# Expert results kept by slot in DRAM and gathered into the residual in SBUF, in place of adding each job's rows in DRAM

**Profile.** The page is one execution under the profiler, slowest core; times in us unless marked ns, Lnnn a source line. Parts: engine busy times, 40 slices in busy tenths (PEclk is TensorE's granted clock), DMA queues, the critical chain, the costliest instruction groups (busy, mean ns, idle before and its releaser), DMA issues.

```text
span 1329.4 us, 16619 instructions
## 1 busy us (share of the span) xinstructions
PE 1203.7 (91%) x6153; PEld 860.0 (65%) x6153; DVE 761.4 (57%) x991; ACT 649.1 (49%) x810; POOL 102.3 (8%) x114
## 2 busy tenths in 40 slices
PE   9999999999999999977777777767799999999998
PEld 8888999988888678422222222222278888888886
DVE  6876655568969979100000000000079999999998
ACT  6676444456758767100000000000078888878886
POOL 1010000000230050200000110000030002001300
PEclk9999999999999989999999899999999999999999
DMA  9944543643656897999999999999999999999990
GB/s 340 381 177 149 190 159 127 237 143 127 254 207 269 323 339 304 340 407 417 410 405 414 382 408 414 412 416 398 418 382 412 415 399 395 409 416 386 415 392 32
DMA packets 118958, 432.67 MB, mean 325 GB/s; under 512 B 7084, under 2 KB 15040, under 8 KB 108144
## 3 DMA queue, kind: packets, MB, share of 16 engines
q1 hardware_dynamic: 115408, 422.82, 81.3%
q0 software_dynamic: 3488, 9.01, 2.9%
HBM read 424.63 MB, written 8.93 MB: 326 GB/s over the span
## 4 chain that ended last, share of the span: by engine, by line
PE 61%; SPq 17%; DMA 14%; DVE 4%; issue 2%; ACT 1%; POOL 0%; DVEq 0%; ACTq 0%; POOLq 0%
SPq L659 15%; PE psum L904 12%; PE psum L899 12%; PE psum L900 12%; DMA raw_ring<-in_moe_w_down 6%; PE psum L893 6%; PE psum L895 5%; PE psum L894 5%; DMA raw_ring<-in_moe_w_up 4%; PE psum L1573 3%; DVE w_lo L462 2%; DMA raw_ring<-in_moe_w_gate 2%; SPq L623 1%; PE psum L1569 1%; PE psum L1533 1%
## 5 line engine op out<-in xcount | busy, mean ns | idle before, releaser
L462 DVE TENSOR_TENSOR w_lo<-raw_ring,w_hi 128x1024 fp32r<-128x1024 f32 x338 | 397.3, 1221 | 41.9 <-ACT w_hi L457 31.6
L457 ACT ACTIVATE w_hi<-raw_ring 128x1024 fp32r<-128x1024 f32 x339 | 356.1, 1061 | 112.9 <-PE psum L904 88.8
L1573 PE MATMUL psum<-raw_ring,xg_full 128*64 128x512 f32 x896 | 208.8, 611 | 68.9 <-DMA raw_ring<-in_moe_w_up 35.2
L1573 PEld LDWEIGHTS psum<-raw_ring,xg_full 128*64 128x64 f32 x896 | 69.3, 140 | 204.0 <-issue 184.1
L444 DVE TENSOR_TENSOR w_lo<-raw_ring,w_hi 128x1024 fp32r<-128x1024 f32 x124 | 151.7, 1231 | 70.6 <-ACT w_hi L436 69.7
L899 PE MATMUL psum<-w_hi,xg_hi 128*128 128x512 f32 x448 | 177.5, 396 | 4.1 <-ACT w_hi L457 4.0
L2746 DVE TENSOR_TENSOR moe_h<-moe_silu,psum 128x1024 f32<-128x1024 f32 (+1 forms) x24 | 42.4, 1768 | 239.6 <-PE psum L1573 223.4
L900 PE MATMUL psum<-w_hi,xg_lo 128*128 128x512 f32 x448 | 176.1, 393 | 0.0
L436 ACT ACTIVATE w_hi<-raw_ring 128x1024 fp32r<-128x1024 f32 x124 | 130.5, 1059 | 90.8 <-PE psum L895 66.8
L904 PE MATMUL psum<-w_lo,xg_hi 128*128 128x512 f32 x448 | 140.7, 395 | 6.1 <-DVE w_lo L462 6.1
L1569 PE MATMUL psum<-raw_ring,moe_hT_full 128*64 128x512 f32 x448 | 102.7, 597 | 35.9 <-DMA raw_ring<-in_moe_w_down 35.9
(11 more groups left out here) (345 smaller groups left out, 1693.5 us busy)
## 6 DMA issues: line engine op xcount, KB each, us to landing
raw_ring<-in_moe_w_gate SPq DMA_DIRECT2D x28, 2048.0 KB, 21.2
raw_ring<-in_moe_w_up SPq DMA_DIRECT2D x28, 2048.0 KB, 21.4
raw_ring<-in_moe_w_down SPq DMA_DIRECT2D x28, 2048.0 KB, 19.1
raw_ring<-in_moe_w_gate SPq DMA_DIRECT2D x56, 1024.0 KB, 18.6
raw_ring<-in_moe_w_up SPq DMA_DIRECT2D x56, 1024.0 KB, 18.5
raw_ring<-in_moe_w_down SPq DMA_DIRECT2D x56, 1024.0 KB, 20.2
raw_ring<-in_ffn_w_gate SPq DMA_DIRECT2D x5, 2048.0 KB, 11.0
raw_ring<-in_ffn_w_up SPq DMA_DIRECT2D x5, 2048.0 KB, 11.0
```

What stands on the lines that cost most here:

```text
L457: act.activation(wh[:, v % SPLITS, :], moe_raw(i, q), ACT.Copy).then_inc(hi_ready, 1)
L462: dve.tensor_tensor(wl[:, v % SPLITS, :], moe_raw(i, q), wh[:, v % SPLITS, :].bitcast(F32), ALU.subtract).then_inc(lo_ready, 1)
L1573: mm = pe.matmul(ps[rows, b, :], xg_full[:, k, rows], weights, start=k == 0, stop=k == KD - 1)
```

**Timings so far.**

| | before |
|---|---|
| time, median of 3 | 1330.13 us |
| the profiled execution, its own time | 1331.16 us |
| its span in the profile | 1329.4 us |
| PE, DVE, ACT, POOL busy | 91%, 57%, 49%, 8% |
| granted TensorE clock, mean | 0.991 of full speed |
| DMA moved | 432.67 MB, mean 325 GB/s |
| software queue (GpSimd's) | 9.01 MB, 2.9% of the 16 engines' span |
| sync queue | 422.82 MB, 81.3% of the 16 engines' span |
| HBM written | 8.93 MB |
| adds into `row_sums` | 10 indirect DMAs, first issued at 540.6 us, last at 1217.1 us, median 9.6 us to landing |

**Reference program.**

```python
def moe_swiglu(h, router_w, wg, wu, wd):
    logits = jnp.einsum('bsd,de->bse', h, router_w, preferred_element_type=jnp.float32)
    top_val, top_idx = lax.top_k(logits, TOP_K)
    gates = jax.nn.softmax(top_val, axis=-1)
    gate = jnp.einsum('bske,bsk->bse', jax.nn.one_hot(top_idx, N_EXPERTS, dtype=jnp.float32), gates).astype(h.dtype)
    out = jnp.zeros_like(h)
    for e in range(N_EXPERTS):
        out = out + gate[..., e:e + 1] * swiglu(h, wg[e], wu[e], wd[e])
    return out
...
            x = x + jnp.concatenate([c_out, d_out], axis=-1) @ w_out_cd[i]
            x = x + moe_swiglu(rms_norm(x, norm_ffn[layer]), router_w[i], moe_w_gate[i], moe_w_up[i], moe_w_down[i])
```

**Change tried.** The DRAM tensor `row_sums` (384 rows) is replaced by `expert_results`, with one row for each slot of each job (128 x 11 rows of 4 KB). GpSimd fills it with zeros by 11 DMAs from a small zeroed tile, issued after the first layer's attention; ScalarE waits for them late in the first part of the second layer's input projection, since the zeroed tile's place is used again later. Each job but the last then stores its 128 scaled rows by one plain DMA into its own slots, in place of two indirect adds. During the last job, when all these stores have landed, GpSimd issues four indirect gathers of 128 rows each (two token tiles x two experts a token) that add into the residual in SBUF; the second two wait for the first two. The store of the residual into `row_sums`, its read back, the tables of home rows and their copies are gone. `expert_results` rows of a token in the last job's expert are still zero. The activations' region stays at the same SBUF address (the offset grows by the 64 bytes of the two small tiles removed ahead of it).

```diff
--- before.py
+++ after.py
@@ -76,10 +76,8 @@
 C_ID, C_IOTA, C_UP, C_ONE = 0, 128, 256, 384
 C_COS, C_SIN, C_LT = 512, 640, 768
 C_TOK = C_LT + 64
-C_SPARE = C_TOK + 2
-C_QUAD = C_SPARE + 1
-C_AWAY = C_QUAD + 1
-C_COLS = C_AWAY + 2
+C_QUAD = C_TOK + 2
+C_COLS = C_QUAD + 1
 QUADS, QROWS = 4, 32
 QD = D // QUADS
 EMPTY = 1024
...
@@ -221,14 +215,12 @@
         small = keep("small", [352])
         meta = keep("meta", [16], I32)
         slot_row = keep("slot_row", [QUADS], I32)
-        home_row = keep("home_row", [2], I32)
-        spare = keep("spare", [1])
         msk = keep("masks", [M_COLS], BF16)
         rope_t = keep("rope_tables", [4, TT, HD])
         rowpar = keep("row_params", [512])
         row_scale = at("row_scale", [2, SEQ], F32, place[0])
         ws_t = keep("gmlp_wT", [GG, P])
-        R0 = place[0] + PHASE + 224
+        R0 = place[0] + PHASE + 288
         act_hi = at("act_hi", [KD, SEQ], F32R, R0)
         act_lo = at("act_lo", [KD, SEQ], F32R, R0 + 8192)
         ffn_hi = at("ffn_in_hi", [KD, SEQ], F32R, R0 + FFN_PHASE)
@@ -298,15 +290,15 @@
         pick_t = at("pick_T", [TT, P], F32R, R1 + 21504)
         rt = at("routing", [520], F32, R1 + 22528)
         count_t = at("count_tables", [2, P], BF16, R1 + 24608)
+        nothing = at("nothing", [QD], F32, R1 + 24576)
         sel_b = at("selected", [TT, NE], BF16, R1 + 25120)
         slot_fill = at("slot_fill", [JCOLS, 2], F32, R1 + 25152)
         slot_quads = at("slot_quarters", [JCOLS, QUADS], I32, R1 + 25248)
-        homes = at("home_rows", [2, JCOLS], I32, R1 + 25440)
         table_row = at("table_row", [2 * TT], I32, R1 + 25536)
 
         x_rows = nc.dram_tensor("x_quarter_rows", (SEQ * QUADS, QD), F32, kind="Internal").ap()
         slots = nc.dram_tensor("slot_table", (P * JCOLS, 2), F32, kind="Internal").ap()
-        sums = nc.dram_tensor("row_sums", (SEQ + P, D), F32, kind="Internal").ap()
+        results = nc.dram_tensor("expert_results", (P * JCOLS, D), F32, kind="Internal").ap()
 
         ps = ctx.enter_context(nc.psum_tensor("psum", [P, 8, 512], F32))
 
@@ -343,7 +335,7 @@
         k0_roped, k1_roped = sem("k0_roped"), sem("k1_roped")
         gv_ms, gv_std, gv_rstd, gv_ready = sem("gv_ms"), sem("gv_std"), sem("gv_rstd"), sem("gv_ready")
         masks_loaded, x_rows_stored, x_rows_gathered = sem("masks_loaded"), sem("x_rows_stored"), sem("x_rows_gathered")
-        slot_row_ready, home_ready, srow_ready = sem("slot_row_ready"), sem("home_row_ready"), sem("slot_token_ready")
+        slot_row_ready, srow_ready = sem("slot_row_ready"), sem("slot_token_ready")
         slots_filled, slots_indexed, slots_written = sem("slots_filled"), sem("slots_indexed"), sem("slots_written")
         tables_loaded, tables_ready, xg_turned = sem("tables_loaded"), sem("tables_ready"), sem("xg_T_ready")
         xs_rows_ready, raw_ready = sem("xs_rows_ready"), sem("raw_T_ready")
@@ -375,8 +367,8 @@
         pair_hT_act, pair_hT_dve = sem("pair_hT_copied_act"), sem("pair_hT_copied_dve")
         last_done, last_added = sem("last_done"), sem("last_added")
         last_hi, last_lo = sem("last_hi"), sem("last_lo")
-        sums_begun, rows_summed, sums_free, sums_loaded = (
-            sem("row_sums_begun"), sem("rows_summed"), sem("row_sums_free"), sem("row_sums_loaded"))
+        results_cleared, y_stored, results_added = sem("results_cleared"), sem("y_stored"), sem("results_added")
+        nothing_ready = sem("nothing_ready")
         gate_row_ready, pickT_ready, zeroed = sem("gate_row_ready"), sem("pickT_ready"), sem("zeroed")
         out_stored = sem("out_stored")
 
@@ -611,8 +603,6 @@
             def job_loads(e, j, static_first, begin=0, stop=JOB_TILES):
 
                 for i in range(begin, stop):
-                    if static_first and i == RING:
-                        store_rows()
                     if static_first and i < RING:
                         sp.wait_ge(lo_ready, tile_last[T_MOE - RING + i] + 1)
                     else:
@@ -658,12 +648,6 @@
                             ks = slice(half * k, half * k + k)
                             sp.dma_start(dst[:, ks, :], src[:, ks, :]).then_inc(
                                 (pair_first_halves(j, v)[0], slot_loaded[slot])[half], 16)
-
-            def store_rows():
-
-                sp.wait_ge(res_added, 12)
-                sp.dma_start(sums[0:SEQ, :].rearrange("(t p) d -> p t d", p=P), xres[:, :, :]).then_inc(sums_begun, 16)
-                sp.dma_start(sums[SEQ:SEQ + P, :], xres[:, 0, :]).then_inc(sums_begun, 16)
 
             for t, (src, nrow, ncol) in enumerate(tiles):
                 if t >= RING:
@@ -710,8 +694,6 @@
             sp.wait_ge(lo_ready, later * JOB_UNITS + (U_MOE + (2 * RING + 1) * (TILE // UNIT)))
             sp.dma_start(raw[0:1, 0, 0:P], const_f32[0:1, 0:P]).then_inc(slot_loaded[0], 16)
 
-            sp.wait_ge(sums_free, later + (1 + PAIRS))
-            sp.dma_start(xres[:, :, :], sums[0:SEQ, :].rearrange("(t p) d -> p t d", p=P)).then_inc(sums_loaded, 16)
             for n in range(2 * TT):
                 half, t = divmod(n, TT)
                 cs = slice(half * 512, half * 512 + 512)
@@ -767,6 +749,13 @@
             pool.wait_ge(q_roped, 1)
             pool.wait_ge(k_roped, 1)
             rope_tables(B_MQ, B_MK)
+            pool.wait_ge(pT_done, 8)
+            pool.memset(nothing[:, :], 0.0).then_inc(nothing_ready, 1)
+            pool.wait_ge(nothing_ready, 1)
+            by_slot = results.rearrange("(p j) d -> p j d", j=JCOLS)
+            for j in range(JCOLS):
+                pool.dma_start(by_slot[:, j, :].rearrange("p (a f) -> p a f", a=QUADS),
+                               nothing[:, :].unsqueeze(1).broadcast_to([P, QUADS, QD])).then_inc(results_cleared, 16)
             for m in range(4):
                 tt, h0, ns = C_ITEMS[m]
                 keys = c_keys(m)
@@ -791,6 +780,7 @@
 
             pool.wait_ge(ct_lo, 7)
             pool.wait_ge(o_ready, C_PAIRS)
+            pool.wait_ge(results_cleared, 16 * JCOLS)
             pool.memset(rt[:, T_GSLOT:T_GSLOT + 1], 0.0).then_inc(zeroed, 1)
             pool.tensor_copy(count_t[:, :, :],
                              cst[:, C_UP:C_UP + 2 * P].rearrange("p (n f) -> p n f", n=2)).then_inc(count_ready, 1)
@@ -833,20 +823,17 @@
                         in_offset=bass.IndirectOffsetOnAxis(ap=slot_row[:, a:a + 1], axis=0),
                         bounds_check=SEQ * QUADS - 1, oob_is_err=False).then_inc(x_rows_gathered, 16)
 
-            def add_rows(n):
+            def add_results(n):
 
                 pool.indirect_dma_start(
-                    out=sums[:, :], out_offset=bass.IndirectOffsetOnAxis(ap=home_row[:, n:n + 1], axis=0),
-                    in_=y[:, :], in_offset=None, bounds_check=SEQ + P - 1, oob_is_err=True,
-                    compute_op=ALU.add).then_inc(rows_summed, 16)
-
-            pool.wait_ge(sums_begun, 32)
-            pool.memset(spare[:, 0:1], 0.0).then_inc(sums_free, 1)
+                    out=xres[:, n // 2, :], out_offset=None, in_=results[:, :],
+                    in_offset=bass.IndirectOffsetOnAxis(ap=table_row[:, n:n + 1], axis=0),
+                    bounds_check=P * JCOLS - 1, oob_is_err=True, compute_op=ALU.add).then_inc(results_added, 16)
+
             write_slots()
             load_slots()
             pool.wait_ge(tables_ready, 1)
             pool.tensor_copy(rt[:, T_GSLOT:T_GSLOT + 1], rt[:, T_SGATE:T_SGATE + 1]).then_inc(gate_row_ready, 1)
-            pool.tensor_copy(home_row[:, :], homes[:, :, 0:1].rearrange("p h j -> p (h j)")).then_inc(home_ready, 1)
             pool.tensor_copy(slot_row[:, :], slot_quads[:, 1, :]).then_inc(slot_row_ready, 1)
             pool.wait_ge(x_rows_stored, 16 * TT)
             pool.wait_ge(slot_row_ready, 1)
@@ -856,19 +843,9 @@
             with pool.Fori(1, jobs) as j:
                 one = pool.snap(pool.to_reg(j))
                 pool.wait_ge(zeroed, 1)
-                pool.wait_ge(home_ready, one)
                 pool.wait_ge(y_act, one)
-                add_rows(0)
-                added_half = pool.snap(pool.to_reg(32 * j - 16))
-                pool.wait_ge(zeroed, 1)
-                pool.wait_ge(rows_summed, added_half)
-                add_rows(1)
+                pool.dma_start(by_slot[:, bass.ds(j - 1, 1), :].rearrange("p j d -> p (j d)"), y[:, :]).then_inc(y_stored, 16)
                 pool.tensor_copy(rt[:, T_GSLOT:T_GSLOT + 1], rt[:, bass.ds(j + T_SGATE, 1)]).then_inc(gate_row_ready, 1)
-                added = pool.snap(pool.to_reg(32 * j))
-                pool.wait_ge(zeroed, 1)
-                pool.wait_ge(rows_summed, added)
-                pool.memset(spare[:, 0:1], 0.0).then_inc(sums_free, 1)
-                pool.tensor_copy(home_row[:, :], homes[:, :, bass.ds(j, 1)].rearrange("p h j -> p (h j)")).then_inc(home_ready, 1)
                 halves = pool.snap(pool.to_reg(2 * j))
                 pool.wait_ge(zeroed, 1)
                 pool.wait_ge(xg_turned, halves)
```

(23 more changed lines are left out.)

**Forecast.** The prediction took the weight stream to bound the two paired jobs and TensorE to bound the kernel elsewhere around the change. Savings of 4 + 3 + 1 = 8 us gave a forecast of 1322.3 us, range 1317.5 to 1328.5.

**Outcome.** New time over old: 0.9927, so faster.

The changed kernel takes 1320.66 us, the median of four runs (1320.38 to 1320.95), against 1330.2 us before: a ratio of 0.9927, 95% interval 0.9914 to 0.9940, so 9.5 us or 0.7% faster. The spans of the two profiled executions differ by 10.7 us (1329.4 and 1318.7).

What follows compares the result with a forecast made beforehand.

Steps and rivals of the forecast that it cites:

- What sets the time: From about 560 to 970 us, the two paired jobs, the weight stream at 411 GB/s is the limit; elsewhere around the change TensorE.
- The rival: waits: Raised for the plain-writes run: the chained software DMAs themselves hold something up, so no more than 1 us faster; no chance given.
- The rival: the clock: Raised for the plain-writes run: TensorE's half clock in 489 to 497 and 964 to 970 us, some 3 us; no chance given.
- job 0's adds: From 540 to 560 us 2.2 MB of stream is missing, 5.4 us, but TensorE stayed busy; counted as 4 us saved in all.
- job 1's adds: In two windows from 740 us 0.67 MB of stream is missing, 1.6 us; with fewer written bytes, about 3 us saved.
- job 2's adds: Where the single experts begin with an almost empty ring, TensorE lost 1.4 us in that window; counted as 1 us saved.
- The adding gathers in the last job: Four gathers cost the engines some 10 us, but the stream thins out over 20 us before TensorE's last tile; no cost.
- The zero fill: 5.8 MB of zeros go out in the first layer's FFN, where the DMA engines are about half idle, and cost nothing.
- The end after the last matmul: Matmul, scaling, addition and store at the kernel's end stay as they are.

**Why the prediction was right, and which of its terms were not.**

**What sets the time.** It was said that the weight stream bounds the paired jobs and TensorE the rest, so that only DMA work taken out of the stream-bound part pays. That held. The stretches with the first pair, the second pair and the first single expert became 3.4, 3.4 and 2.8 us shorter, 9.6 us together, and the time fell by 9.5 us (1330.2 to 1320.66 us). The second single expert and the stretch from there to the end took 117.5 and 124.6 us before, 117.5 and 124.7 after, with their adds gone too.

**The main cause.** An indirect DMA that adds into DRAM takes the DMA engines about twice the time of its bytes, and this came out of the weight stream. With the ten adds turned into plain writes of the same rows, in the same chain of waits, the kernel took 1324.68 us against 1330.99 us on the same chip (interval of the ratio 0.9935 to 0.9968), and the three stretches 5.7 us less than before (1.0, 2.3 and 2.4). The other way round, with the changed kernel's one plain store a job turned into one add, they took 2.9 us more, half as much for half as many adds. The second 0.52 MB a job is the next part: with the rows stored twice by plain DMAs the three stretches took 541.6 us, 2.3 us more than with one store. Between plain indirect writes one after the other (543.2 us) and two plain stores at once (541.6 us) 1.6 us are left, the sum of 2.5 us in the first pair, 0.0 in the second and -0.9 in the first single expert. 5.7 + 1.6 + 2.3 = 9.6 us. Each of these figures comes from one profile of each kernel, and the -0.9 us says how far a single stretch can be trusted. In the measured times only the step from adds to plain writes is clear; the kernel with one add a job (1324.56 us, interval 0.9933 to 0.9966) and the changed one (0.9914 to 0.9940) overlap a little, and that with two stores (1322.39 us, 0.9918 to 0.9951) can't be told from the changed one.

**The rival: waits.** Before, GpSimd waited for each add before it issued the next, and ScalarE waited for both before it overwrote the rows. With the adds turned into plain writes all these waits were still there, and yet 6.3 us of the time were gone, so they are not the main cause. But in the stretch with the first pair they most likely are a part: of its 3.4 us only 1.0 came with the adding, and 2.5 lie between chained indirect writes and two plain stores at once. Before, the second DMA of job 0's rows waited for the first and was in flight from 547.5 to 557.6 us, on top of a running stream. Two plain stores had landed by 543.9 us, as the stream began to pause with a full ring, which took up their delay. Moving 0.52 MB out of the time in which the stream is the limit is worth 1.3 us (at 411 GB/s); where the rest of the 2.5 us comes from stays open, and no run removed the wait alone.

**The rival: the clock.** TensorE restarts at the lower level (0.5 of full speed, 1.2 GHz) after some of its idle stretches. At 490 to 498 us this cost at most 3.4 us in the profile before and 1.7 us in the one after, more than the 1.2 us by which job 0 ended earlier. But the kernel with plain writes, the same program up to there, lost nothing there. It follows no edit, so it is no gain of the change. Inside the two pairs the lower level made TensorE's work longer by at most 1.7 and 4.9 us before, 0 and 5.6 us with plain writes, and 0 and 1.7 us after. It did not set their length: with plain writes the second pair was 2.3 us shorter than before in spite of the larger loss, and in the profiles before, with plain writes and after the DMA engines were at least 97% busy in every window of 2 us from 548 to 990 us, so the stream never waited for TensorE there. The Trainium skill, "TensorE: Matmul & The Clock Gate", "Part 1: The HAM clock gate", calls the point of the transition run-variable; the profiles here agree. At the start of the first single expert, which was 2.8 us shorter, the profile before ran at 0.72 and 0.50 for 4 us and the one after at full clock throughout. But with plain writes the clock was as low there (0.75 and 0.50) and the stretch took 118.9 us, 2.4 less than before; and without fill and gathers it was low too (0.50 and 0.65 for 4 us), and the stretch took 118.6 us, as after (118.5 us).

**The terms.** For job 0's adds 4 us were forecast, from 2.2 MB that were missing between 540 and 560 us; the stretch gave 3.4. The size was near, but most of that missing traffic is not the adds': after the change 1.3 MB are still missing there (281 and 410 GB/s), since the ring is full for a while (DMA share 0.40 and 0.56 at 542 to 546 us). The 0.9 MB that came back are 2.2 us and the 0.52 MB less to write are 1.3 us, 3.5 together by this estimate. For job 1's adds, 3 us; the second pair gave 3.4. For job 2's adds, at the start of the single experts, 1 us was forecast and it gave 2.8: this is the term that was mis-sized. It had been priced by TensorE's idle time in one window of 10 us (1.4 us), not by the stream. Two windows at 362 and 363 GB/s lack 0.97 MB, 2.4 us, and one add's bytes less are 1.3 us, so the stream's price was 3.7 us, and with an empty ring most of it is paid. The sum of 8 us was low by 1.5 us, nearly all of it in this term (the sum gives 1322.1 us from 1330.13; 1322.3 was written down).

**What was to cost nothing.** The adding gathers in the last job were priced at some 10 us of the engines and expected to lie under TensorE. They do: with gathers and zero fill taken out the two last stretches took 117.4 and 124.6 us, as with them. The price was right too: from 1200 to 1240 us 363 GB/s were moved with the gathers and 410 without, so 1.9 MB are missing beside the 2.1 MB that the gathers move, and both together are 9.7 us at 411 GB/s. The zero fill had been placed wrongly: not in the first layer's FFN but at 94 us, beside the first layer's attention part, where the engines had been idle for the most part (61 GB/s at 100 to 110 us before, 410 after). TensorE's busy time in the first 160 us is the same, 157.11 and 157.04 us, so the error had no price that shows; job 0 ended 2.3 us earlier without fill and gathers, of which the clock explains up to 1.7. The end after the last matmul is the same chain as before.

**What to carry to other kernels.**

Where a stream of weights is the limit, count every DMA in it by the engines' time and not by its bytes: the page's share of the queue beside its MB shows it (2.9% and 1.8% of the span for the same 9.01 MB), and so does the rate in fine windows. Look also at when a DMA goes out: one that is in flight while the stream has to pause costs it little, and one that waits for an earlier DMA may miss that pause. Results that are combined later can be stored plainly and added once, at a place where another engine is the limit, even if more bytes are moved in all. Price what falls at the edge of a stream-bound stretch by the stream as well, as long as the ring is empty there.

**What the runs showed of the hardware that was not expected.**

- An indirect DMA that adds 0.52 MB into DRAM took the 16 engines about 1.4 us more than a plain store of the same bytes (11.4% and 6.8% of 30 us), and from issue to landing 9.8 us beside 7.8 us. The page's HBM reads are 424.63 MB with the adds and with plain writes in their place, so the adds' reads are not counted.
- An indirect write without an add cost the engines no more a MB than a plain store (2.5 and 2.6 us).
- Gathers that add into SBUF show the same price as adds into DRAM: 363 GB/s with them and 410 without over 40 us, so 1.9 MB missing beside the 2.1 MB that they move.
- The half clock after the same idle stretch in the program (3.0 and 2.6 us long) appeared in one profile and not in another of the same code: 0.60, 0.50, 0.50 and 1.00, 1.00, 1.00 in the same three windows of 2 us.
- Fill writes in pieces of 1 KB from the software queue, 5.77 MB beside the weight loads, ran at up to 410 GB/s in all, with the DMA share at 1.03 from 100 to 120 us, and TensorE was as busy as without them (157.04 and 157.11 us of the first 160).
